# Second block's attention: VectorE's steps beside a unit are moved ahead of the unit's normalisation

**Trace summary.** One profiled execution on the slowest core, in us unless ns is written; L12 is line 12 of the kernel. 1 busy time (PEld: TensorE's weight loads), 2 busy tenths in 40 slices (PEclk: granted clock), 3 DMA queues, 4 the chain that ended last, 5 costly groups with the idle time before them and its releaser, 6 DMA issues.

```text
span 2383.3 us, 36172 instructions
## 1 busy us (share of the span) xinstructions
PE 2273.9 (95%) x15501; PEld 1593.8 (67%) x15502; DVE 916.8 (38%) x2168; ACT 391.0 (16%) x903; POOL 27.9 (1%) x52
## 2 busy tenths in 40 slices
PE   7989999998999999998999999889899999989999
PEld 5758998876763444434444444366589998659999
DVE  3664887448420000000000010034656733457763
ACT  3222100022320000000000000014520002451101
POOL 1010000000100000000000000000000000000000
PEclk8998999998899999999999999999999999999999
DMA  9471478933169999999989999982225463323541
GB/s 358 166 252 36 159 248 310 384 114 107 36 247 378 369 409 411 409 413 407 384 305 364 408 410 410 411 285 103 71 80 169 177 194 126 123 71 107 176 157 41
DMA packets 240082, 582.97 MB, mean 245 GB/s; under 512 B 22170, under 2 KB 106658, under 8 KB 227636
## 3 DMA queue, kind: packets, MB, share of 16 engines
q1 hardware_dynamic: 239348, 580.52, 65.6%
q0 software_dynamic: 576, 0.13, 0.0%
HBM read 579.58 MB, written 1.05 MB: 244 GB/s over the span
## 4 chain that ended last, share of the span: by engine, by line
PE 83%; DMA 6%; DVE 5%; SPq 2%; ACT 2%; issue 1%; DVEq 0%; ACTq 0%
PE wrk L2486 13%; PE acc L876 8%; PE acc L2546 5%; PE acc L3272 5%; PE acc L3304 5%; PE wrk L2471 4%; PE wrk L3304 4%; PE wrk L3272 4%; PE acc L1658 3%; DMA ring<-in_moe_w_down_dram 3%; PE acc L879 3%; PE wrk L2493 3%; PE wrk L1658 3%; PE acc L953 2%; PE acc L2529 2%; PE acc L968 2%
## 5 line engine op out<-in xcount | busy, mean ns | idle before, releaser
L2486 PE MATMUL wrk<-ring,hT 128*64 128x512 f32 (+1 forms) x1792 | 348.1, 542 | 6.7 <-DMA ring<-in_moe_w_up_dram 3.4
L2730 DVE TENSOR_TENSOR scratch<-scratch,wrk 128x512 f32<-128x512 f32 (+4 forms) x32 | 24.5, 767 | 802.3 <-PE wrk L2486 594.9
L2486 PEld LDWEIGHTS wrk<-ring,hT 128*64 128x64 f32 x1792 | 126.2, 137 | 203.9 <-issue 186.9
L876 PE MATMUL acc<-hT,ring 128*128 128x256 f32 x1024 | 232.5, 384 | 1.3 <-ACT scratch L909 0.5
L876 PEld LDWEIGHTS acc<-hT,ring 128*128 128x128 f32 x1024 | 194.0, 192 | 29.9 <-issue 1.9
L2546 PE MATMUL acc<-ring,scratch 128*64 128x512 f32 x784 | 177.7, 597 | 14.9 <-DMA ring<-in_moe_w_down_dram 14.9
L3349 DVE TENSOR_TENSOR ring<-ring 128x512 f32<-128x512 f32 (+1 forms) x192 | 155.2, 862 | 1.2
L2546 PEld LDWEIGHTS acc<-ring,scratch 128*64 128x64 f32 x784 | 54.0, 136 | 116.9 <-issue 102.2
L3304 PE MATMUL acc<-scratch,ring 128*128 128x128 f32 x1024 | 117.6, 275 | 0.0
L3304 PEld LDWEIGHTS acc<-scratch,ring 128*128 128x128 f32 x1024 | 116.0, 192 | 0.0
L2665 ACT ACTIVATE scratch<-wrk 128x512 f32<-128x512 f32 (+4 forms) x32 | 21.1, 661 | 527.2 <-PE wrk L2518 527.2
(11 more groups left out here) (459 smaller groups left out, 3002.9 us busy)
## 6 DMA issues: line engine op xcount, KB each, us to landing
ring<-in_moe_w_gate_dram SPq DMA_DIRECT2D x56, 2048.0 KB, 20.3
ring<-in_moe_w_up_dram SPq DMA_DIRECT2D x56, 2048.0 KB, 20.7
ring<-in_moe_w_down_dram SPq DMA_DIRECT2D x56, 2048.0 KB, 18.9
ring<-in_w_ada_dram SPq DMA_DIRECT2D x24, 2048.0 KB, 17.5
ring<-in_w_up_dram SPq DMA_DIRECT2D x32, 1024.0 KB, 6.6
ring<-in_w_down_dram SPq DMA_DIRECT2D x32, 1024.0 KB, 6.6
ring<-in_w_out_dram SPq DMA_DIRECT2D x8, 2048.0 KB, 9.0
ring<-in_w_in_dram SPq DMA_DIRECT2D x8, 1536.0 KB, 15.9
```

What stands on the lines that cost most here:

```text
L876: mm = pe.matmul(acc[p0:p0 + m, bank, 0:S], cols(k), hT[:, k, :], start=(k == 0), stop=(k == KD - 1))
L2486: mm = pe.matmul(flat_wrk[h * HD:h * HD + HD, lo:lo + n2], hT[:, k, 0:HD], w[:, at_, h * n2:(h + 1) * n2], start=(k == 0), stop=(k == KD - ...
```

**Old kernel.**

| what | value |
|---|---|
| time, median of 3 runs (lowest to highest) | 2392.45 us (2381.07 to 2392.51) |
| span of the profiled execution | 2383.3 us |
| TensorE (PE) busy | 2273.9 us, 95% |
| VectorE (DVE) busy | 916.8 us, 38% |
| ScalarE (ACT) busy | 391.0 us, 16% |
| chain that ended last | PE 83%, DMA 6%, DVE 5% |

**Reference program.**

```python
def masked_softmax(s, mask):
    s = jnp.where(mask, s.astype(F32), NEG_INF)
    m = jnp.max(s, axis=-1, keepdims=True)
    p = jnp.exp(s - m) * mask
    return p / jnp.maximum(jnp.sum(p, axis=-1, keepdims=True), 1e-30)

def second_block(x, positions, ...):
    for l in range(DEPTH):
        h = rms_norm_2(x, ln1_gain[l])
        proj = h @ w_in[l]
        ... = jnp.split(proj, offsets, axis=-1)
        o_nsa = nsa_mixer(partial_rope(nsa_q ...), ...)     # 6 heads x 3 branches, masked_softmax each
        o_mla = mla_mixer(mla_cq, mla_ckv, mla_kpe, ...)    # norms, w_uq and w_ukv, rope, 5 heads
        o_ret = retention_mixer(ret_q, ret_k, ret_v, ret_gate, ...)  # rope on q and k, 5 heads
        mixed = jnp.concatenate([o_nsa, o_mla, o_ret], axis=-1)
        x = x + mixed @ w_out[l]
        h = rms_norm_2(x, ln2_gain[l])
        x = x + jnp.square(jax.nn.relu(h @ w_up[l])) @ w_down[l]
    return rms_norm_2(x, final_gain)
```

**Change tried.**

`att_dve` gets a second hook, `ahead`, called between `masked(u + 1)` and `probs(u)`. The second block passes its steps there instead of as `beside`; the first block's attention is untouched. TensorE's and ScalarE's programs stay as they are.

```diff
-        def att_dve(dve, tag, branches, beside=lambda u: None):
+        def att_dve(dve, tag, branches, beside=lambda u: None, ahead=lambda u: None):
...
             for u, b in enumerate(branches):
                 if u + 1 < len(branches):
                     masked(u + 1, branches[u + 1])
+                ahead(u)
                 probs(u, b)
                 if u % 2 and u >= 3:
                     heads_out(dve, tag, branches, u - 3, u - 1)
                 beside(u)
...
-            att_dve(dve, tag, branches2(l), beside)
+            att_dve(dve, tag, branches2(l), ahead=beside)
```

**Forecast.** TensorE was taken to bound the second block's attention beside projections, VectorE's chain the late units. Waits of 10 us a layer, 20 for two, with little given back, led to 2411 us, range 2399 to 2420.

**After the run.** The edit cost 1.5% of the run time.

The changed kernel takes 2426.48 us (median of 4 runs, 2417.03 to 2427.16); the kernel before, run beside it, 2387.44 us (4 runs, 2381.07 to 2392.51). The ratio is 1.015, with a 95% interval of 1.0126 to 1.0173: slower by 39 us, where 19 had been forecast.

What follows compares the result with a forecast made beforehand.

Steps and rivals of the forecast that it cites:

- Bound by TensorE while projections stand beside the units: Second block's attention, units 0 to 9: TensorE is the bound, busy for all of 20 us, VectorE for 12.24.
- The waits of units 1, 3, 5 and 7: Second block's attention: transposes wait for VectorE, per layer 2.0 us each in units 1 and 7, 3.6 in 3, 0.5 net in 5.
- The even units: Second block's attention, units 2, 4, 6 and 8: about 0.35 us each, other units' scores and values covering the rest.
- The late units: Second block's attention, units 11 to 15: VectorE's chain sets the pace in either order; 0.5 us a layer for unit 15's hand-over.
- 20 us for two layers, nothing of it absorbed: Both layers' second-block attention: 10 us lost a layer, none absorbed later because the MLP behind is bound by TensorE.
- The other side, shorter late units through rotations done earlier: Late attention units: earlier rotations free banks and save more than early turns lose, giving 2384 us; chance of faster 0.04.

**Why the prediction was right in kind and wrong in size.**

The forecast was 2411 us, 19 more than the kernel before, in a range of 2399 to 2420; measured were 2426.48 us, 39 more than the 2387.44 us beside it. The direction was right, and so was the place, the second block's attention; one whole term was missing.

**The main cause.** In the changed kernel VectorE does sums of squares, rotations and the latents' scaling before the normalisation that TensorE's transposes of the same unit (the turn) wait for. In units 1, 3, 5 and 7 TensorE's order has those transposes directly behind the matmuls of what stands beside, so it stands idle for the rest of VectorE's work. With VectorE's order left changed and TensorE's idle time filled by useless products, so that its clock stayed at full level, the attention from the first scores beside projections to the turn of unit 16 took 82.08 us in each layer, against 70.29 and 70.42 us before: 23.5 us of waits for both. The changed kernel without filler took 89.50 and 86.91 us for the same part, at 0.90 and 0.94 of the clock: 12.2 us more, because matmuls behind the waits ran at TensorE's lower level. In the first layer a projection of 16 matmuls took 6.04 us instead of 3.62 right behind a wait of 3.21 us. The last 3.3 us arose behind unit 16, where the first layer ran partly at half clock (0.50 for 6 us of it) in work that the change does not touch. 23.5, 12.2 and 3.3 make 39.0, the growth of both layers' attention. Counted in the changed kernel's own trace the split is 21.2 us of idle time and 17.8 us of longer work with as many matmuls.

**Bound by TensorE while projections stand beside the units: right.** Nothing of the delay was made up for later. From the first layer's output projection to the second layer's attention both kernels took 305.7 us, and from the second layer's to the end 249.7 us before and 249.3 after.

**The waits of units 1, 3, 5 and 7: right.** The forecast was 2.0 us each for units 1 and 7, 3.6 for unit 3 and 0.5 net for unit 5. The transposes waited 1.96, 2.22 and 3.21 us, and 1.76 for unit 5, where 1.28 us of another wait disappeared. With only these four units changed the attention grew by 21.5 us in both layers (the kernel took 2407.60 against 2387.38 us), with all others changed by 8.3 us (2393.29 us).

**The even units: right.** For units 2, 4, 6 and 8 about 0.35 us each was forecast; the waits were 0.44, 0.41, 0.44 and 0.33 us in the first layer. Scores and values of other units stand between rotation and turn there and cover the rest.

**The late units: mis-sized.** For units 11 to 15, where VectorE was said to set the pace, 0.5 us a layer was forecast. The row that was given for it shows TensorE busy for 15.41 and VectorE for 14.61 of 20 us, which does not name the engine that sets the pace. With the clock kept up, the part from the turn of unit 10 to that of unit 16 took 17.82 us in both layers, against 16.24 and 16.38 before: 1.6 and 1.4 us. The earlier rotations did end TensorE's bank waits of 1.84 and 0.86 us; the turns of units 11 to 15 then waited 0.88, 1.51, 0.50 and 1.30 us in their place, more than was given back.

**"20 us for two layers, nothing of it absorbed" as the whole cost: the step that failed.** The sum of the waits was near (20 forecast, 21.2 to 23.5 measured). The prediction priced an idle TensorE at the idle time alone. The clock that TensorE loses by standing idle was not a term, although the rows of the stretch with waits had shown 0.93 of the clock beside 1.00 where it was busy throughout. It was worth 15.5 us, four tenths of the outcome, or 17.8 if all longer work is counted. The kernel before had shown the price once, too: behind waits of 1.28 and 0.30 us eight score matmuls late in the attention took 2.77 us in the first layer and 1.55 in the second.

**The other side, shorter late units through rotations done earlier: did not happen**, by the 17.82 against 16.24 and 16.38 us above.

**What stays open.** How much clock a given wait costs: the same waits of 1.96 us in unit 1 left the first layer's next projection at 3.62 us and stretched the second layer's to 5.30 us, the wait of 3.21 us in unit 3 did the reverse (6.04 and 3.62 us), and changing units 1, 3, 5 and 7 and the other units apart cost 9 us less than changing them together. The sum over a layer is measured in one profiled execution of each kernel; nothing shown here forecasts the fall behind one wait. By total times the useless products gave back 19.7 us (2408.69 us with them against 2389.35 of the kernel before, where the changed kernel was 39.0 slower), by the two attentions cut out of the traces 13.3, so the clock's share is known only roughly.

**What to carry to other kernels.**

When a step moves ahead of another on one engine, look at who waits for the step that is pushed back, and at what that engine does meanwhile: here the same VectorE work cost nothing behind the normalisation, 0.4 us where scores and values stood between, and 2 to 3 us where the turn came next. If the engine that is made to wait is TensorE and it had been busy throughout at full clock, price its waits above their length (here 39.0 us for 21 to 23.5 us of waits; with only part of the units changed 21.5 us for 14.9 and 8.3 us for 6.2), and look at the granted clock of the stretch, not only at the waits. To part waits from clock, fill the idle time with useless matmuls of the same length, and read how long one of them takes from the trace before trusting the number of them (here 0.22 us where 0.16 had been assumed).

**What the hardware showed that was not expected.**

Waits of 1.8 to 3.2 us within otherwise dense TensorE work were followed by stretches of several microseconds at the lower level of the clock; over the 116.4 us of the first layer the mean was 0.87. Keeping TensorE busy for 78.6 instead of 74.2 us up to unit 16 of the first layer, with useless products, made that part 7.4 us shorter (82.08 against 89.50). And the fall did not come after every such wait, nor in the order of their lengths: behind the same 1.96 us the next projection took 3.62 us in the first layer and 5.30 in the second, behind the same 3.21 us 6.04 in the first and 3.62 in the second.
